# A decoder's state scan: the product of a sample's state with C, in four fused instructions or in one product and one sum

**Profile.** The page is one execution under the profiler, slowest core; times in us unless marked ns, Lnnn a source line. Parts: engine busy times, 40 slices in busy tenths (PEclk is TensorE's granted clock), DMA queues, the critical chain, the costliest instruction groups (busy, mean ns, idle before and its releaser), DMA issues.

```text
span 2294.9 us, 35274 instructions
## 1 busy us (share of the span) xinstructions
PE 2223.7 (97%) x14643; PEld 2124.8 (93%) x14643; DVE 1279.2 (56%) x1925; ACT 728.6 (32%) x1340; POOL 849.3 (37%) x437
## 2 busy tenths in 40 slices
PE   9989999999999999999999999999999999999997
PEld 9889999999999999999889889989988998999987
DVE  5654455333333337444595883686388368774456
ACT  5422011000000003322355652355255235342235
POOL 0015344344444434332213544453354444343321
PEclk9999999999999999999999999999999999999999
DMA  9531111111111113433212421332242124143332
GB/s 292 178 123 37 51 41 50 43 46 46 46 46 46 46 46 94 148 111 132 91 38 81 124 89 47 90 114 78 60 120 87 52 77 131 40 139 119 120 132 91
DMA packets 256712, 202.99 MB, mean 88 GB/s; under 512 B 7483, under 2 KB 239627, under 8 KB 255541
## 3 DMA queue, kind: packets, MB, share of 16 engines
q1 hardware_dynamic: 206302, 128.81, 19.3%
q10 hardware_dynamic: 50279, 72.35, 9.4%
HBM read 180.68 MB, written 21.14 MB: 88 GB/s over the span
## 4 chain that ended last, share of the span: by engine, by line
PE 79%; DVE 13%; ACT 4%; issue 2%; DMA 1%; ACTq 0%; DVEq 0%; POOL 0%; SPq 0%; POOLq 0%
PE acc L830 44%; PE acc L859 12%; PE acc L1153 5%; PE acc L1029 2%; PE acc L887 2%; PE acc L1300 2%; DVE bc L2572 1%; PE acc L1457 1%; PE acc L1452 1%; PE acc L1442 1%; PE acc L1267 1%; DVE xsq_sum L2278 1%; PE M L1281 1%; PE acc L1099 1%; PE acc L1205 1%
## 5 line engine op out<-in xcount | busy, mean ns | idle before, releaser
L693 POOL TENSOR_TENSOR w_hi<-w_raw,zero 128x1024 fp32r<-128x1024 f32 x147 | 292.1, 1987 | 1135.4 <-PE acc L830 791.3
L830 PE MATMUL acc<-h_hi,w_hi 128*128 128x344 f32 x2472 | 552.6, 332 | 13.4 <-DVE w_lo L2208 5.8
L830 PE MATMUL acc<-h_lo,w_hi 128*128 128x344 f32 x2472 | 526.4, 321 | 0.0
L830 PE MATMUL acc<-h_hi,w_lo 128*128 128x344 f32 x2472 | 524.0, 320 | 0.0
L830 PEld LDWEIGHTS acc<-h_hi,w_hi 128*128 128x128 f32 x2472 | 413.6, 189 | 35.6 <-issue 23.8
L830 PEld LDWEIGHTS acc<-h_lo,w_hi 128*128 128x128 f32 x2472 | 419.6, 190 | 0.0
L830 PEld LDWEIGHTS acc<-h_hi,w_lo 128*128 128x128 f32 x2472 | 414.4, 189 | 0.0
L696 POOL TENSOR_TENSOR w_lo<-w_raw,w_hi 128x1024 fp32r<-128x1024 f32 x147 | 390.3, 2655 | 11.5
L2270 DVE TENSOR_TENSOR x<-acc,x 128x1032 f32<-128x1032 f32 x144 | 177.0, 1231 | 280.1 <-PE acc L859 217.6
L2572 DVE SCALAR_TENSOR_TENSOR xb<-raw,prm,xb 128x1024 f32<-128x1024 f32 x48 | 95.9, 1999 | 111.5 <-ACT xb L1930 110.3
L1794 ACT ACTIVATE prob<-M,mx,nrstd 128x256 f32<-128x256 f32 x64 | 36.1, 565 | 172.4 <-DVE mx L2447 139.9
(11 more groups left out here) (396 smaller groups left out, 3923.8 us busy)
## 6 DMA issues: line engine op xcount, KB each, us to landing
w_raw<-in_w_in_even SPq DMA_DIRECT2D x48, 512.0 KB, 3.8
w_raw<-in_w_in_odd SPq DMA_DIRECT2D x41, 512.0 KB, 3.8
cache<-in_cache_mem_k ACTq DMA_DIRECT2D x16, 1024.0 KB, 7.8
cache<-in_cache_mem_v ACTq DMA_DIRECT2D x16, 1024.0 KB, 5.1
dec<-acs_rows ACTq DMA_DIRECT2D x32, 512.0 KB, 3.8
w_raw<-in_w_out_even SPq DMA_DIRECT2D x16, 512.0 KB, 3.6
w_raw<-in_w_xa_q SPq DMA_DIRECT2D x16, 512.0 KB, 4.0
w_raw<-in_w_xa_o SPq DMA_DIRECT2D x16, 512.0 KB, 3.3
```

Of the source, the lines that this page charges most:

```text
L693: pool.tensor_tensor(hi, raw_ap, zcol.to_broadcast([P, width]), ALU.add).then_inc(w_hi_done, 1)
L830: ins = pe.matmul(acc[a][:, n * 512:n * 512 + CH], wt[:, s, w], mv[:, k, n * CH:(n + 1) * CH], start=(k == 0 and j == 0), stop=(k == KT - ...
```

**Timings so far.**

| what | before |
| --- | --- |
| time, median of 3 runs (lowest to highest) | 2296.94 us (2295.13 to 2298.24) |
| profiled execution: its time / its span | 2296.81 us / 2294.9 us |
| TensorE matmul busy | 2223.7 us (97%) |
| VectorE busy | 1279.2 us (56%), 1925 instructions |
| ScalarE busy | 728.6 us (32%) |
| GpSimd busy | 849.3 us (37%) |
| chain that ended last, by engine | TensorE 79%, VectorE 13%, ScalarE 4%, issue 2% |

**Computes.**

```python
D_MODEL, SEQ, DEC_BATCH = 1024, 1024, 8
SSM_GROUPS, SSM_HEADS, SSM_HEAD_DIM, SSM_STATE, SSM_CHUNK = 4, 32, 64, 128, 128

def ssd_scan(x, dt, A, Bm, Cm, s0):
    ...
    a_cs = jnp.cumsum(dt * A, axis=2)
    xdt = x * dt[..., None]
    ...
    y_diag = jnp.einsum('bclsge,bcsgep->bclgep', cb[..., None] * decay, xdt)
    chunk_states = jnp.einsum('bcsgn,bcsgep->bcgepn', Bm, xdt * to_end[..., None])
    chunk_decay = jnp.exp(a_cs[:, :, -1])

    def step(s, inp):
        dec, st = inp
        return dec[..., None, None] * s + st, s

    s_fin, s_in = lax.scan(step, s0, ...)
    y_off = jnp.einsum('bclgn,bcgepn->bclgep', Cm, s_in) * jnp.exp(a_cs)[..., None]
    return (y_diag + y_off).reshape(...), s_fin
```

**Patch.** In `sample(b)` the four `tensor_tensor_reduce` instructions, each of which multiplies one 128x128 tile and sums it into one column, become one `tensor_tensor` product of all four tiles into `bx` and one `tensor_reduce` of `bx` along its last axis into the four columns. `step` counts the product on a semaphore and makes VectorE wait for it; `st_read` is counted by the sum.

```diff
                 def sample(b):
                     dve.wait_ge(st_new, NB * g + b + 1)
-                    for i in range(XT):
-                        ins = dve.tensor_tensor_reduce(out=bx[:, i, :], in0=st[:, b % 2, i, :], in1=bcs[:, b % 2, 1, :], scale=1.0,
-                                                       scalar=0.0, op0=ALU.mult, op1=ALU.add, accum_out=yss[:, i, b:b + 1])
-                    ins.then_inc(st_read, 1)
+                    step(dve.tensor_tensor(bx[:, :, :], st[:, b % 2], bcs[:, b % 2, 1, :].unsqueeze(1).to_broadcast([P, XT, N]), ALU.mult))
+                    dve.tensor_reduce(yss[:, :, b:b + 1], bx[:, :, :], AX, ALU.add).then_inc(st_read, 1)
```

**Forecast.** TensorE, busy 97% of the span, bounds the kernel. Two exposed samples (0.9 us) and a tail (0.47 us) a group give at most 5.5 us, about 4.3 us after absorption: 2301.2 us, 2297.8 to 2305.5 in 8 of 10 cases.

**Outcome.** The edit hardly moved the run time (+0.14%).

| what | before | after |
| --- | --- | --- |
| time, median of 20 runs (lowest to highest) | 2296.8 us (2294.99 to 2298.24) | 2299.81 us (2298.25 to 2302.34) |
| profiled execution: its time / its span | 2296.81 / 2294.9 us | 2301.04 / 2299.2 us |
| VectorE busy, instructions | 1279.2 us, 1925 | 1291.3 us, 1733 |

The ratio is 1.0014, with a 95% interval of 1.0008 to 1.0021: 3.0 us slower, with 192 instructions fewer on VectorE. (The profile counts each of the 128 fused instructions twice, as the multiplication and as the reading of its sum, so 256 records become 64.)

What follows compares the result with a forecast made beforehand.

Steps and rivals of the forecast that it cites:

- The price of a sample: VectorE per sample: 0.85 us now, about 1.3 us with product, wait and a sum of 0.6 to 0.7 us.
- What is hidden: In chunks with three pieces of projection, VectorE's 0.81 us idle after the sample exceeds the added 0.47 us.
- What is exposed: Chunks about the fifth and sixth of each group: two samples cost time, 0.9 us a group.
- the two signs: About the fifth and sixth chunks: VectorE goes straight to the next instruction; TensorE waits once a group for the new state.
- The group's tail: After the eighth sample, the chain to the group's norm, where TensorE waits at the end: 0.47 us more a group.
- The sum of the scan: Exposed samples and tails over four groups: at most 4 x 1.4 = 5.5 us.
- The loss that reaches the end: Whole kernel: about 4.3 us slower, left of at most 5.5 us after some is absorbed.
- The way to a much slower end: Product held up like the state's decay (1193 ns, not 680), six of eight samples exposed: about 2308 us; no separate chance given.

**Why the prediction was right.**

**The main cause.** A sample takes VectorE 1.32 us instead of 0.85 us, because every product is written and then read again by a sum of its own, and in three of the eight samples of a group (3, 4 and 7, counted from 0) little or nothing hides the added 0.47 us. With the long form in samples 3, 4 and 7 alone, the stretch from the first state product to the last group's output projection took 683.21 us, as with the whole change (683.15 us); with the long form in the other five alone it took 678.10 us, as before (678.09 us). With the sum cut to a quarter of its elements, which makes a sample 0.92 us long, it took 679.00 us.

**The price of a sample: right.** About 1.3 us was forecast, from an estimate of 0.6 to 0.7 us for the sum out of a sum of 96 elements; it is 0.72 us for product and wait and 0.60 us for the sum. The Trainium skill, VectorE: DVE Perf Modes, "The perf-mode tier table", gives `tensor_reduce` and an fp32 `tensor_tensor` the same single-rate mode. The trace agrees: 687 and 684 ns (medians) for 512 elements. The fused form passes its elements once, in four instructions that start 0.21 us apart.

**What is hidden: right in the outcome, in part by another way.** The forecast was that chunks with three pieces of projection hide the addition in VectorE's idle time, 0.81 us after the sample. Five of eight samples were hidden, but only samples 0 and 1 in that way, where the idle time fell from 0.81 to 0.33 us. Sample 2 goes straight on to the next instruction and still cost nothing: the decay of the state behind it was held up less by GpSimd (0.76 instead of 1.23 us). Samples 5 and 6 were hidden by a decay 0.19 us shorter and by waits for TensorE further on. The forecast had not looked at these places.

**What is exposed: right in place and size.** Two samples a group and 0.9 us were forecast; 0.94 to 0.97 us were measured, before chunks 5 and 6, where TensorE's wait for the new state grew from 3.5 us in 4 waits to 7.3 us in 8. One of the two signs it was read from was weak, though: that VectorE goes from the sample straight to the next instruction holds for sample 2 as well, which cost nothing. That TensorE already waited there once a group was the sign that held.

**The group's tail: a little too large.** 0.47 us a group was forecast; three groups lost 0.35 to 0.41 us and the last 0.08 us. That the three came so near the forecast is partly luck, since two large shifts that it did not name nearly cancel: the small addition behind the last sample now meets an instruction of GpSimd and takes 1.80 instead of 0.19 us, and the copy that begins the norm's sum takes 0.68 instead of 2.89 us. In the last group VectorE had waited 0.48 us for ScalarE, which hid the longer sample. The sum of the scan was forecast as 5.5 us at most; it is 5.06 us.

**The loss that reaches the end: forecast 4.3 us, measured 3.0 us, with an interval of 0.08 to 0.21% (1.8 to 4.8 us).** The 1.2 us taken off for what is absorbed came from no row, and no run shows it: the scan fell short of the 5.5 us by only 0.4 us, in the tails. In the profiled pair the rest of the program after the scan was 1.5 us shorter with the change: from the first matmul of the last output projection to the end 2299.2 - 1957.28 = 341.9 us, against 2294.9 - 1951.48 = 343.4 us. In that pair it goes with TensorE's clock, not with absorbed waiting (next section but one). So it is partly luck that 4.3 us lies inside the interval.

**The way to a much slower end did not come.** The forecast's rival was that the product would be held up as the decay of the state is, which reads two SBUF operands as well, with six of eight samples exposed and about 2308 us. What holds the decay is GpSimd. The product was held in 7 of 32 samples, where VectorE had waited for GpSimd's new state: there it took 1.52 us, 0.84 us over 0.68 us. But the first fused instruction had been held in the same place by the same 0.84 us (1.12 against 0.28 us), so the change paid nothing new.

**What to carry to other kernels.**

Fewer instructions are not less time: a fused multiply-and-sum that passes the data once is replaced at a loss by two full passes, even where four instructions become two. Before pricing such a change by its total, find the places where the engine goes straight on and another engine is waiting for it; here three of eight samples carried all of it. And look at what the instruction's semaphore releases: when the other engine starts can be worth more than the instruction itself (0.70 us in the decay against 0.47 us in the sample here).

**What the runs showed of the hardware that had not been expected.**

**A release 0.6 us sooner was worth as much as the lost pass.** With the product rather than the sum counting the semaphore that frees GpSimd, the long form took 2297.18 us, ratio 1.0002 to the kernel before. The decay of the state on VectorE, which reads two SBUF operands, takes 0.68 us by itself and 1.38 us where GpSimd's `st<-st,bx` is in the middle of its 1.27 us; the early release let GpSimd's instruction end in time. The Trainium skill, SBUF — State Buffer, "Who interferes with whom", says that a VectorE instruction with two SBUF inputs contends with a GpSimd instruction that reads SBUF; the summary table of the same page says that the one issued second stands until the first has finished. The trace agrees: 0.70 us more, and the decay (1523.60 + 1.38 = 1524.98 us) ends 0.56 us after GpSimd's instruction (1523.15 + 1.27 = 1524.42 us). All 24 held decays of the kernel before and all 32 of the kernel after end 0.54 to 0.56 us behind the instruction of GpSimd that they began beside. By itself a decay takes 0.68 us, so it goes on about 0.12 us ahead of GpSimd's recorded end. The same section says that `tensor_reduce` does not contend on trn2. With the change no sum ran beside GpSimd, so that kernel cannot show it; with the early release 21 of the 32 sums did, for about 0.6 us each, and took the same 0.69 us. Whether the fused form with an earlier release would beat the kernel before was not tried.

**TensorE's clock fell behind the scan in one profiled execution and not in the other.** Busy time by stretch, 20 to 28 us after the first matmul of the last output projection, right behind a wait of 1.87 us (us, then busy and count of PE, PEld, DVE, ACT and POOL, granted clock, DMA share, GB/s), before:

```profile
1971.48:1979.48 8.00, 7.70 (x39) 7.73 (x40) 7.65 (x6) 2.32 (x2) 5.60 (x2) 0.79 0.20 70
```

and after:

```profile
1977.28:1985.28 8.00, 7.70 (x49) 7.73 (x50) 7.83 (x6) 2.32 (x2) 5.60 (x2) 1.00 0.23 79
```

TensorE was busy for the same 7.70 us, but got 39 matmuls done instead of 49. The 0.79 is a mean over stretches at 1.2 and at 2.4 GHz. In the timeline three matmuls took 1.06 us at the lower level before the change,

```profile
1973.76 1.06 PE L887 MATMUL acc<-o_hi,w_hi 128*128 128x344 f32 x3
```

and after it, at the full clock of 2.4 GHz:

```profile
1979.09 0.64 PE L887 MATMUL acc<-o_hi,w_hi 128*128 128x344 f32 x3
```

The kernels with the long form in the five hidden samples, with the short sum and with the early release show 0.79 in this stretch as well; the one with the long form in the three exposed samples shows 1.00 and, like the kernel after, a shorter rest of the program (342.1 us). In the kernel whose product goes to the other buffer while the sum still counts the release, the clock was 1.00 here, but lower 28 to 68 us after that first matmul (0.91 instead of 0.96), and its rest was as long as before, 343.4 us. So the fall can come at another place in another execution. Whether the change shifts its chance, and so explains why the median moved by 3.0 us while the scan lost 5.06 us, is not settled by these profiles. The clocks recorded for whole executions point that way: in the mean 0.9938 in 20 runs with the change, and 0.9929 in the 33 runs of the kernel before that stand beside the experiments.
